# Writing a permuted normalised row at its source, and running one group of modulation sums in a single piece

### Which function is being tuned?

```python
def swiglu(x, w_in, w_out):
    a, b = jnp.split(x @ w_in, 2, axis=-1)
    return (jax.nn.silu(a) * b) @ w_out
# first stack, ffn1 and ffn2
x = x + 0.5 * swiglu(rms_norm(x, ffn1_norm[l]), ffn1_w_in[l], ffn1_w_out[l])
...
x = x + 0.5 * swiglu(rms_norm(x, ffn2_norm[l]), ffn2_w_in[l], ffn2_w_out[l])
# second stack, for l in two layers
mod = c_act @ ada_w[l] + ada_b[l]                    # 6 * 1024 columns
...
h = rmsnorm(x, norm2_g[l]) * (1.0 + sc2) + sh2
x = x + g2 * grouped_moe(h, w_router, router_bias, w_gate[l], w_up[l], w_down[l])
```

### Which lines change?

There are two parts. In the normalisation ahead of the experts, both engines write `xn` with its columns already in the permuted order (`rows_first=True`), so that transposes and the low part read contiguous columns; the copy that makes `xn_hi` moves from VectorE, ahead of its share of `turn`, to ScalarE, behind its share. In the SwiGLU blocks, all eight steps of the last modulation group stand ahead of the last `product`, `hidden` and `split`.

```diff
@@ gpsimd, each layer
                 pool.wait_ge(s["xn_hi"], l + 1)
-                by_row = xn[:, :, :].rearrange("p t (h q k) -> p (t h) k q", h=2, k=4)
-                hi, lo = [z[:, :, :].rearrange("p t (h k q) -> p (t h) k q", h=2, k=4) for z in xn_parts]
-                pool.tensor_tensor(lo, by_row, hi.bitcast(F32), ALU.subtract).then_inc(s["xn_lo"], 1)
+                pool.tensor_tensor(xn_parts[1][:, :, :], xn[:, :, :], xn_parts[0][:, :, :].bitcast(F32), ALU.subtract)\
+                    .then_inc(s["xn_lo"], 1)
@@ scalar, norm(..., rows_first=False)
-                A(xn[:, 1, :], x[:, 1, :], ACT.Copy, scale=stat[:, 3, 1:2]).then_inc(s["xn"], 1)
+                out, src = (as_rows(xn[:, 1, :]), by_row(x[:, 1, :])) if rows_first else (xn[:, 1, :], x[:, 1, :])
+                A(out, src, ACT.Copy, scale=stat[:, 3, 1:2]).then_inc(s["xn"], 1)
@@ scalar, each layer (by_row "p (h q k) -> p h q k", as_rows "p (h k q) -> p h q k")
-                norm(next(roots), "x", 7 + 4 * l)
+                norm(next(roots), "x", 7 + 4 * l, rows_first=True)
                 turn(6 + 2 * l, hT, lambda k: modp[:, 1, k:k + 1], lambda k: modp[:, 0, k:k + 1])
+                A(xn_parts[0][:, :, :], xn[:, :, :], ACT.Copy).then_inc(s["xn_hi"], 1)
@@ tensor, turn: strided columns (by_row) become contiguous ones
-                turn(6 + 2 * l, by_row=True)
+                turn(6 + 2 * l)
@@ vector, normalise_x(rows_first=False)
-                ts(xn[:, 0, :], x[:, 0, :], stat[:, 3, 0:1], None, M).then_inc(s["xn"], 1)
+                out, src = (as_rows(xn[:, 0, :]), by_row(x[:, 0, :])) if rows_first else (xn[:, 0, :], x[:, 0, :])
+                ts(out, src, stat[:, 3, 0:1], None, M).then_inc(s["xn"], 1)
@@ vector, ffn (ffn1 and ffn2)
-                modulate(5, range(KC // 2))
+                modulate(5, range(KC))
                 product(0, n - 1)
                 hidden(0, n - 1)
                 split(0, 3 * n - 1)
-                modulate(5, range(KC // 2, KC))
@@ vector, each layer
-                normalise_x()
-                v.wait_ge(s["xn"], 2 * (6 + 2 * l))
-                cp(as_rows(xn_parts[0][:, :, :]), by_row(xn[:, :, :])).then_inc(s["xn_hi"], 1)
+                normalise_x(rows_first=True)
```

More of the change, by code:

```diff
@@ L695, in _, with norm @@
             squares = [0]
-            def norm(run, event, count, split=None):
+            by_row = lambda z: z.rearrange("p (h q k) -> p h q k", h=2, k=4)
+            as_rows = lambda z: z.rearrange("p (h k q) -> p h q k", h=2, k=4)
+            def norm(run, event, count, split=None, rows_first=False):
                 squares[0] += 1
@@ L1209, in _, with turn @@
             PARTS = ((0, 0), (0, 1), (1, 0))
-            def turn(run, rows_=xn, ks=range(KC), by_row=False):
+            def turn(run, rows_=xn, ks=range(KC)):
                 pe.wait_ge(s["xn"], 2 * run)
@@ L1215, in turn @@
                     for t in range(T):
-                        c = slice(512 * (k // 4) + k % 4, 512 * (k // 4 + 1), 4) if by_row else slice(k * P, (k + 1) * P)
                         ins = tr(bank[4 + k // 2][:, (k % 2) * SEQ + t * P:(k % 2) * SEQ + (t + 1) * P],
-                                 rows_[:, t, c], ident[:, :])
+                                 rows_[:, t, k * P:(k + 1) * P], ident[:, :])
                     if k % 2:
@@ L2000, in _, with normalise_x @@
             squares = [0]
-            by_row = lambda z: z.rearrange("p t (h q k) -> p (t h) q k", h=2, k=4)
-            as_rows = lambda z: z.rearrange("p t (h k q) -> p (t h) q k", h=2, k=4)
-            def normalise_x():
+            by_row = lambda z: z.rearrange("p (h q k) -> p h q k", h=2, k=4)
+            as_rows = lambda z: z.rearrange("p (h k q) -> p h q k", h=2, k=4)
+            def normalise_x(rows_first=False):
                 squares[0] += 1
```

### What does the profiler show before the change?

How to read it: one execution, slowest core, us unless ns; L and a number is a source line. 1 busy time by engine, 2 the same in 40 slices (tenths; PEclk the granted TensorE clock), 3 DMA queues, 4 the chain that set the end, 5 groups by cost and what they waited for, 6 DMA issues and landing times.

```text
span 1619.3 us, 27015 instructions
## 1 busy us (share of the span) xinstructions
PE 1438.1 (89%) x10732; PEld 1176.9 (73%) x10732; DVE 956.6 (59%) x1450; ACT 655.2 (40%) x996; POOL 45.1 (3%) x101
## 2 busy tenths in 40 slices
PE   6999998689999898989598999969999878898994
PEld 6999988469999696987465666649799655565662
DVE  5888857658888754886724443344578853334432
ACT  5444444534444453553124443334364412433331
POOL 3300000000000000000100000000000020000000
PEclk9999999799999999998789999989999888999998
DMA  9899765057997655323259999985532334999995
GB/s 318 268 348 353 274 217 181 2 182 251 337 346 284 211 168 170 106 79 130 78 228 378 410 394 399 395 289 171 170 118 92 104 117 162 409 392 392 388 394 224
DMA packets 159728, 401.95 MB, mean 248 GB/s; under 512 B 6410, under 2 KB 102332, under 8 KB 143260
## 3 DMA queue, kind: packets, MB, share of 16 engines
q1 hardware_dynamic: 158648, 398.77, 67.9%
q0 software_dynamic: 624, 0.93, 0.2%
q10 hardware_dynamic: 372, 1.07, 0.2%
HBM read 399.70 MB, written 1.05 MB: 247 GB/s over the span
## 4 chain that ended last, share of the span: by engine, by line
PE 73%; DVE 13%; ACT 5%; DMA 5%; issue 3%; ACTq 0%; DVEq 0%; SPq 0%
PE bank L1364 14%; PE bank L1253 8%; PE bank L1377 7%; PE bank L1441 6%; PE bank L1265 6%; PE bank L1449 6%; PE bank L1241 5%; PE bank L1500 3%; DMA sb_ring<-in_w_up 3%; PE bank L1292 3%; PE bank L1489 2%; DMA sb_ring<-in_w_gate 2%; PE bank L1515 2%; DVE sb_w_lo L2183 1%; DVE sb_w_lo L2088 1%
## 5 line engine op out<-in xcount | busy, mean ns | idle before, releaser
L1364 PE MATMUL bank<-sb_hT_hi,sb_w_hi 128*128 128x256 f32 x704 | 199.6, 284 | 3.1 <-DVE sb_w_lo L2097 2.1
L1364 PE MATMUL bank<-sb_hT_lo,sb_w_hi 128*128 128x256 f32 x704 | 197.7, 281 | 0.0
L1364 PE MATMUL bank<-sb_hT_hi,sb_w_lo 128*128 128x256 f32 x704 | 197.4, 280 | 0.0
L2109 DVE TENSOR_TENSOR sb_w_lo<-sb_ring,sb_w_hi 128x1024 fp32r<-128x1024 f32 x128 | 151.2, 1223 | 63.6 <-ACT sb_w_hi L791 63.5
L791 ACT ACTIVATE sb_w_hi<-sb_ring 128x1024 fp32r<-128x1024 f32 x128 | 128.7, 1054 | 115.0 <-PE bank L1364 114.7
L2088 DVE TENSOR_TENSOR sb_w_lo<-sb_ring,sb_proj_hi 128x1024 fp32r<-128x1024 f32 x100 | 117.8, 1219 | 61.5 <-ACT sb_proj_hi L771 61.5
L1441 PE MATMUL bank<-sb_ring,sb_arena 128*32 128x128 f32 (+1 forms) x2304 | 136.4, 311 | 9.1 <-DMA sb_ring<-in_w_gate 5.5
L1364 PEld LDWEIGHTS bank<-sb_hT_hi,sb_w_hi 128*128 128x128 f32 x704 | 133.6, 190 | 4.9 <-DVE sb_w_lo L2097 2.5
L1364 PEld LDWEIGHTS bank<-sb_hT_lo,sb_w_hi 128*128 128x128 f32 x704 | 134.7, 191 | 0.7
L1253 PE MATMUL bank<-sb_w_lo,sb_hT_hi 128*128 128x256 f32 x480 | 134.9, 281 | 0.0
L1364 PEld LDWEIGHTS bank<-sb_hT_hi,sb_w_lo 128*128 128x128 f32 x704 | 133.4, 189 | 0.0
(11 more groups left out here) (529 smaller groups left out, 2828.6 us busy)
## 6 DMA issues: line engine op xcount, KB each, us to landing
sb_ring<-in_w_up SPq DMA_DIRECT2D x64, 1024.0 KB, 7.4
sb_ring<-in_w_gate SPq DMA_DIRECT2D x64, 1024.0 KB, 7.5
sb_ring<-in_w_down SPq DMA_DIRECT2D x64, 1024.0 KB, 7.9
sb_ring<-in_w_in SPq DMA_DIRECT2D x46, 1024.0 KB, 5.4
sb_ring<-in_ffn_w_in SPq DMA_DIRECT2D x44, 1024.0 KB, 9.5
sb_arena<-in_ada_w SPq DMA_DIRECT2D x32, 1280.0 KB, 7.4
sb_ring<-in_ffn_w_out SPq DMA_DIRECT2D x22, 1024.0 KB, 8.3
sb_ring<-in_w_out SPq DMA_DIRECT2D x12, 1024.0 KB, 4.9
```

Source lines behind the costliest of these rows:

```text
L1364: ins = mm(bank[4 + 2 * p + b][:, jj * SEQ:(jj + 1) * SEQ], w[wp][:, k, jj * P:(jj + 1) * P], h_parts[hp][:, k, :], start=k == 0 and m == ...
L2109: ins = tt(w_lo[:, slot, c], ring[:, slot, c], w_hi[:, q % 2, c].bitcast(F32), ALU.subtract)
```

### How long did it take before?

| | |
|---|---|
| median of 3 runs | 1618.74 us |
| lowest, highest run | 1614.41, 1621.17 us |
| profiled execution, its own time | 1621.17 us |
| span of the profile | 1619.3 us |
| PE busy | 1438.1 us, 89% |
| DVE busy | 956.6 us, 59% |
| ACT busy | 655.2 us, 40% |
| POOL busy | 45.1 us, 3% |
| chain that ended last | PE 73%, DVE 13%, ACT 5%, DMA 5% |

### Did it help?

Slower: a run takes 1.1% more time than it did.

The kernel with the change takes 1634.41 us in the median (1631.54 to 1639.37, 4 runs) against 1616.58 us before (1609.95 to 1621.17, 4 runs). The ratio is 1.0113, 95% interval 1.0086 to 1.0142, so it is slower, by less than 2% but clear of noise: some 18 us (1.13% of 1616.6; 14 to 23 by the interval).

A forecast was written before the change was run, and what follows sets the result against it. The prediction took TensorE to be bound by VectorE at the end of each SwiGLU block. It summed 1618.7 + 11.6 (transfer and work) + 4 (clock) to about 1634 us, range 1627 to 1639.

The forecast's parts named there:

- The path: End of each SwiGLU block: TensorE waits for VectorE's last split, so steps put ahead of product add all their 3.11 us.
- Nothing gained behind: Behind the last split of each SwiGLU block: emptying the four steps' place gains nothing, as VectorE still waits 0.18 us there.
- Transfer and work: Ahead of the last product: VectorE waits for the second tile, then works 3.1 us; 5.8 us per block, together 11.6 us.
- The clock: Last chunk of each SwiGLU block: TensorE's idle grows to about 7 us, its clock falls; 2 us per block, 4 in all.
- The normalisation: Ahead of the experts: cast leaves VectorE, ScalarE has room for the copy, gathering waits for routing; 0 to 1 us either way.
- The way to no slowdown: Faster transposes start the router some 2 us earlier per layer, clock stays up, delay partly recovered: about 1623 us; same 0.10.

### Why was the prediction right, and where a term was mis-sized?

The kernel became slower by 1.13% (interval 0.86% to 1.42%), and the main cause is the one forecast: all eight modulation steps now stand ahead of the last chunk's product, in both SwiGLU blocks. With that part of the change alone the kernel took 1630.84 us against 1613.92 us, ratio 1.0101 (1.0060 to 1.0142). With it, TensorE stood 6.8 to 7.4 us ahead of the last chunk, where it had stood 1.3 us.

- **The path.** The forecast read that TensorE waited for VectorE ahead of the last chunk, so that anything put ahead of product there lands on the path. It does: the end of ffn1 grew by 8.8 us and that of ffn2 by 7.8 us.
- **Nothing gained behind.** The four steps that left the place behind the split had ended before TensorE's results came (VectorE waited 0.18 us for them before). After, VectorE waits 5.64 us there, and no time came back.
- **Transfer and work.** The forecast was 2.7 us of waiting for the second tile and 3.1 us of work, 5.8 us per block. Measured: 3.02 + 3.12 us in ffn1 and 2.44 + 3.11 us in ffn2. That the transfer counts by itself was shown by moving one step instead of four: 0.75 us of work put product 3.1 us later, and the block's end 4.7 us later.
- **The clock.** The forecast was 2 us per block because TensorE restarts at half clock. With the modulation part alone, the granted clock was 0.50 behind the gap; with the gap filled by matmuls that nothing reads it stayed at 1.00, and the block's end came 2.6 and 2.2 us earlier. The step held, and was sized a little low, 4 us where 4.8 us came. The row it was drawn from shows less than was read in it: in the routing stretch of the kernel before, the granted clock was 0.50 already ahead of that idle time of 5 us (800 to 806 us), so this idle time is not what lowered it there. The Trainium skill, page "TensorE: Matmul & The Clock Gate", Part 1, says: "the default state is throttled, and activity releases the throttle." The traces agree: half of full speed, 1.2 of 2.4 GHz, behind an idle 6.93 us, full speed behind the filled one.
- **The normalisation: the step that missed.** It was put at 0 to 1 us either way; it costs 1.8 us per layer, 3.6 us by the traces, and alone measured 1.0038 (1.0011 to 1.0066). The argument that the cast on VectorE was hidden was true (its next step waits for the transposes before and after). But two new costs were not seen. First, the row is now written with a step of 512 bytes: ScalarE's 1024 elements take 2.23 us instead of 1.15, and the transposes wait for them (TensorE's idle time ahead of them grew from 4.91 to 5.99 us in layer 0). The Trainium skill, page "SBUF — State Buffer", in its note on cachelines under "Door 1: The DMA port swizzle", says that accesses within one 16-byte line are at full bandwidth and that each one crossing to a new line pays; ScalarE's 2.23 us and VectorE's 1.33 us (0.75 before) agree. TensorE's 16 transposes show no such penalty: they took 3.69 us with a step of 16 bytes and 3.67 us with contiguous columns, both at a granted clock of 0.50. Second, the forecast counted on room for the copy on ScalarE and looked only at the gathering as its reader. POOL's subtraction reads the copy, starts 7.25 us behind the write of the row instead of 3.49, and still runs when routing begins. VectorE's first routing step, 32 elements wide, then lasts until POOL is done: 0.93 us in layer 0 and 2.02 us in layer 1, against 0.19 us before. In layer 1 the router's products ran at a higher clock, so that this hold alone makes the 1.8 us there.
- **The way to no slowdown.** The forecast named transposes that run faster and start the router earlier, a clock that stays up, and delay taken back later. None came: the transposes took the same time, the router's products started 1.1 us later behind the write of the row in layer 0 (7.11 us, 6.03 before), the clock fell, and between the two blocks some 1.5 us more were lost instead of taken back.

By the traces the parts add to 8.8 + 7.8 + 1.8 + 1.8 = 20.2 us, and 21.7 us with the loss between the blocks, whose cause is open; the forecast had 15.6 us and about nothing for the normalisation. The forecast 1634 us and the measured 1634.41 us agree so closely by luck: the forecast set out from 1618.7 us, while the kernel before took 1616.58 us in the median of four runs, and the timed difference of about 18 us (14 to 23) holds all three sums. The two profiled spans differ by 12.1 us only: in the one before, a stretch per layer that the diff does not touch took 28.9 us at a lowered clock, and 26.1 us in five other traces, among them that of the normalisation part alone; another, after ffn2, took 2.9 us more than after. What is left of that gap, about 1 us, was not traced.

### What carries over to other kernels?

Work that an engine does behind its last hand-over may be free where it stands, and the same work ahead of that hand-over costs in full, together with the wait for its data and the half clock that follows the longer gap: read what the engine's next step waits for at both places. When a layout is made at its source, count the strided write on the path, and look up who starts on the result of every operation that is moved, also on engines that seem idle. A busy time that jumps on a tiny operation can be a wait in disguise.

### What did the runs show of the hardware?

A small VectorE operation with both operands in SBUF was held while POOL ran a subtraction that reads SBUF, and the profile books this as busy time. Layer 1 after:

```profile
1339.25 2.02 DVE L2789 TENSOR_TENSOR sb_dist<-sb_dist,sb_rbias 128x32 f32<-128x32 f32 x1 [1.13 <-ACT sb_dist L1193]
...
1336.71 4.52 POOL L680 TENSOR_TENSOR sb_xn_lo<-sb_xn,sb_xn_hi 128x2048 fp32r<-128x2048 f32 x1 [7.99 <-ACT sb_xn_hi L1191]
```

POOL ends at 1341.23 us and the VectorE operation at 1341.27. The one thing on POOL that this step does wait for, a small operation ahead of the subtraction, had ended 8 us before the subtraction began (POOL's idle 7.99 us). With the modulation part alone, where POOL's operation is the old one, layer 1 happened to bring the same meeting, while layer 0 did not (0.19 us):

```profile
1331.73 5.56 POOL L682 TENSOR_TENSOR sb_xn_lo<-sb_xn,sb_xn_hi 128x2048 fp32r<-128x2048 f32 x1 [4.32 <-DVE sb_xn_hi L2772]
...
1336.81 0.52 DVE L2787 TENSOR_TENSOR sb_dist<-sb_dist,sb_rbias 128x32 f32<-128x32 f32 x1 [1.04 <-ACT sb_dist L1189]
```

It ends at 1337.33 us, POOL at 1337.29. With one modulation step moved it met in layer 1 (0.30 us), with the gap filled in both layers (0.62 and 0.53 us). VectorE's operations on PSUM under the same POOL operations were not stretched (the copy of the router's rows took 0.42 us in both kernels). The Trainium skill, page "SBUF — State Buffer", section "Who interferes with whom", says that a VectorE instruction with two SBUF inputs contends with a GpSimd instruction that reads SBUF, and that the one that comes second is blocked until the first is through; all eight meetings in these traces agree, to 0.06 us: two after, two with the normalisation part alone, one with the modulation part alone, one with one step moved and two with the gap filled.

POOL's subtraction itself became faster with contiguous columns, 4.52 us instead of 5.55 us, but it starts later by more than that.
